# Second attention half: transposes directly behind the scores, products with values last, VectorE's rests in front of the next logits

### What does this kernel compute?

```python
def dsa_block(start, q, k, v, q_idx, k_idx, w_idx, k_top):
    ...
    score = jnp.where((s[None, :] <= t[:, None])[None], score, -jnp.inf)
    _, idx = lax.top_k(score, k_top)
    ...
    logits = jnp.einsum('bqhd,bqkhd->bhqk', qb, kg) * (D_HEAD ** -0.5)
    logits = jnp.where(sel_ok[:, None], logits, -jnp.inf)
    p = jax.nn.softmax(logits, axis=-1)
    return jnp.einsum('bhqk,bqkhd->bqhd', p, vg)

def hybrid_mixer(h, w_in, b_gate, w_branch_sb, w_branch_dsa, w_out, k_top):
    ...
    o_sb = lax.map(lambda st: stick_breaking_block(st, q_sb, k_sb, v_sb), starts)
    o_ds = lax.map(lambda st: dsa_block(st, q_ds, k_ds, v_ds, q_ix, k_ix, w_ix, k_top), starts)
    ...
    merged = gate_sb * (o_sb @ w_branch_sb) + gate_ds * (o_ds @ w_branch_dsa)
    return merged @ w_out
```

### What does the change do?

From step 66 on (`SECOND_HALF`), TensorE runs the first list of a step's products behind the transposes instead of in front of them. VectorE runs the rests of job j-3 in front of the logits of job j; before, it ran those of job j-2 behind the logits of job j. The rests of the values and the scaling of a pair of heads move one step later on VectorE, and with them the rounding of the scaled pair on ScalarE and its rest on GpSimd. The arithmetic is the same.

```diff
--- before.py
+++ after.py
@@ -124,6 +124,7 @@
 JOBS = [(t, H * t + h, i) for t in (SB, DS) for h in range(H) for i in BLOCKS]
 NJ = len(JOBS)
 Z_END = list(itertools.accumulate(len(ZCH[i]) for _, _, i in JOBS))
+SECOND_HALF = NJ // 2 + 2
 NZ_SB = Z_END[NJ // 2 - 1]
 RELOAD = [NJ // 2 + 6 + 10 * p_ for p_ in range(4)]
 PAIR_AT = [NJ // 2 + 16 * (p_ + 1) + 4 for p_ in range(3)] + [NJ + 1]
@@ -683,7 +684,7 @@
                             pool.wait_ge(or_hi, p + 1)
                             pool.tensor_tensor(o_lo[:, p, :], o_raw[0][:], o_hi[:, p, :].bitcast(F32), ALU.subtract).then_inc(or_lo, 1)
                     for p in range(3):
-                        if j == PAIR_AT[p]:
+                        if j == PAIR_AT[p] + 1:
                             pool.wait_ge(op_hi, p + 1)
                             pool.tensor_tensor(o_lo[:, 4 + p, :], o_pair[p][:], o_hi[:, 4 + p, :].bitcast(F32), ALU.subtract).then_inc(op_lo, 1)
 
@@ -831,8 +832,9 @@
                 for j in range(NJ + 5):
                     if j < NJ:
                         scores(j)
-                    for k, slots in PRODUCTS[j][0]:
-                        product(k, slots)
+                    if j < SECOND_HALF:
+                        for k, slots in PRODUCTS[j][0]:
+                            product(k, slots)
                     for n, kt in FILL[j][0]:
                         project(n, kt)
                     if 2 <= j < NJ + 2:
@@ -843,6 +845,9 @@
                         turn_sums(PAIR_AT.index(j))
                     for n, kt in FILL[j][1]:
                         project(n, kt)
+                    if j >= SECOND_HALF:
+                        for k, slots in PRODUCTS[j][0]:
+                            product(k, slots)
                     for k, slots in PRODUCTS[j][1]:
                         product(k, slots)
 
@@ -1227,6 +1232,8 @@
                         stick(j - 1)
                     if j > NJ // 2 and j % 16 == 0:
                         reciprocals((j - NJ // 2) // 16 - 1)
+                    if j > SECOND_HALF and j - 3 < NJ:
+                        rest_weights(j - 3)
                     if j < NJ and JOBS[j][0] == DS:
                         logits(j)
                     if j < NJ + 5:
@@ -1235,15 +1242,16 @@
                     due += SEARCH[j][0]
                     while spent < due:
                         spent += next(search, 1e9)
-                    if 2 <= j < NJ + 2:
+                    if 2 <= j < SECOND_HALF:
                         rest_weights(j - 2)
                     for k in (OUT_AT[j - 1] if j else ()):
                         if k >= 4 * H:
                             add_bottom(k)
-                    if j % NB == 4 and j // NB + 1 < 2 * H:
-                        rest_values(j // NB + 1)
-                    if j in PAIR_AT:
-                        scale_pair(PAIR_AT.index(j))
+                    late = int(j > SECOND_HALF)
+                    if (j - late) % NB == 4 and (j - late) // NB + 1 < 2 * H:
+                        rest_values((j - late) // NB + 1)
+                    if j - late in PAIR_AT:
+                        scale_pair(PAIR_AT.index(j - late))
                     if j < NJ + 5:
                         for n in ENDS[j][1]:
                             rest(n)
```

### What did one profiled run look like?

How to read it: one execution, slowest core, us unless ns; L and a number is a source line. 1 busy time by engine, 2 the same in 40 slices (tenths; PEclk the granted TensorE clock), 3 DMA queues, 4 the chain that set the end, 5 groups by cost and what they waited for, 6 DMA issues and landing times. The chain is left out here.

```text
span 1745.0 us, 23454 instructions
## 1 busy us (share of the span) xinstructions
PE 1638.4 (94%) x8360; PEld 1384.4 (79%) x8360; DVE 1245.4 (71%) x1966; ACT 851.5 (49%) x1650; POOL 539.7 (31%) x332
## 2 busy tenths in 40 slices
PE   4999899999999999889889999989999999999997
PEld 4889888799877777777777878768888878888885
DVE  5287798888988989687873435785454548777878
ACT  5266555555445545576751133555555543333334
POOL 1111254555434435321102450475545510000000
PEclk6999999999999999998989999999999999999999
DMA  4564434344233233355304443243444365443434
GB/s 172 155 194 124 128 120 134 108 137 114 89 106 107 92 106 107 91 134 135 86 1 163 139 169 121 72 158 133 145 149 174 136 229 217 157 159 131 169 138 103
DMA packets 101372, 231.23 MB, mean 133 GB/s; under 512 B 11192, under 2 KB 25848, under 8 KB 101256
## 3 DMA queue, kind: packets, MB, share of 16 engines
q1 hardware_dynamic: 100680, 227.64, 40.7%
q0 software_dynamic: 576, 2.10, 0.7%
HBM read 155.83 MB, written 73.86 MB: 132 GB/s over the span
## 5 line engine op out<-in xcount | busy, mean ns | idle before, releaser
L710 PE MATMUL bk<-x_hi,w_hi 128*128 128x512 f32 (+2 forms) x832 | 308.7, 371 | 1.2 <-PEq L353 1.2
L710 PE MATMUL bk<-x_lo,w_hi 128*128 128x512 f32 (+2 forms) x832 | 299.3, 360 | 0.0
L710 PE MATMUL bk<-x_hi,w_lo 128*128 128x512 f32 (+2 forms) x832 | 298.5, 359 | 0.0
L666 POOL TENSOR_TENSOR pt_lo<-a_buf,pt_hi 128x512 fp32r<-128x512 f32 (+3 forms) x104 | 138.4, 1347 | 193.0 <-ACT pt_hi L930 192.8
L334 POOL TENSOR_TENSOR w_lo<-w_raw,w_hi 128x1024 fp32r<-128x1024 f32 x53 | 130.4, 2460 | 190.9 <-ACT w_hi L330 190.7
L1087 DVE TENSOR_SCALAR_CACHE_REDUCE counted<-sc,small 128x272 uint8<-128x272 f32 (+6 forms) x217 | 182.5, 891 | 0.9
L1674 PE MATMUL bank<-v_hi,f_hi 128*128 128x512 f32 x448 | 174.3, 389 | 0.0
L1674 PE MATMUL bank<-v_hi,f_lo 128*128 128x512 f32 x448 | 174.3, 389 | 0.0
L1674 PE MATMUL bank<-v_lo,f_hi 128*128 128x512 f32 x448 | 174.3, 389 | 0.0
L710 PEld LDWEIGHTS bk<-x_hi,w_lo 128*128 128x128 f32 x832 | 158.5, 191 | 17.6
L710 PEld LDWEIGHTS bk<-x_hi,w_hi 128*128 128x128 f32 x832 | 159.1, 191 | 16.1 <-issue 1.3
(11 more groups left out here) (228 smaller groups left out, 3861.0 us busy)
## 6 DMA issues: line engine op xcount, KB each, us to landing
w_raw<-w_units SPq DMA_DIRECT2D x57, 512.0 KB, 3.7
f_raw<-f_d SPq DMA_DIRECT2D x28, 1024.0 KB, 5.0
u_raw<-w_units SPq DMA_DIRECT2D x32, 512.0 KB, 4.8
f_d<-f_s SPq DMA_DIRECT2D x64, 256.0 KB, 2.2
b<-w_units SPq DMA_DIRECT2D x16, 1024.0 KB, 8.3
f_d<-c SPq DMA_DIRECT2D x48, 256.0 KB, 2.1
k_hi<-k_d SPq DMA_DIRECT2D x32, 260.0 KB, 5.6
k_lo<-k_d SPq DMA_DIRECT2D x32, 260.0 KB, 6.1
```

Of the source, the lines that this page charges most:

```text
L666: pool.tensor_tensor(pt_of(pt_lo, j, tiles), raw, pt_of(pt_hi, j, tiles).bitcast(F32), ALU.subtract).then_inc(sb_lo, 1)
L710: mm = pe.matmul(pj[b][:, 0:c1 - c0], w[:, s, kt, :], a[:, kt, c0:c1], start=kt == 0 and k == 0, stop=kt == KT - 1 and k == 2)
```

### What were the times without the change?

| | |
|---|---|
| median of three runs | 1745.53 us |
| profiled execution, its own time | 1746.8 us |
| span in its trace | 1745.0 us |
| granted TensorE clock, mean | 0.972 |
| TensorE matmuls busy | 1638.4 us (94%) |
| TensorE weight loads busy | 1384.4 us (79%) |
| VectorE busy | 1245.4 us (71%) |
| ScalarE busy | 851.5 us (49%) |
| GpSimd busy | 539.7 us (31%) |

### Did it help?

Run time went up by 0.96%.

| | before | after |
|---|---|---|
| median | 1738.42 us (5 runs, 1737.89 to 1750.38) | 1758.76 us (5 runs, 1754.13 to 1761.64) |
| ratio | | 1.0096 (95% interval 1.0058 to 1.0135) |
| span in the trace | 1745.0 us | 1759.7 us |
| first logits to first output projection | 723.2 to 918.3: 195.1 us | 723.0 to 932.9: 209.9 us |

The kernel is slower by 0.96%, some 17 us. The ratio is not that of the two medians, which lie 20.3 us apart; the means are 1742.04 and 1758.79 us, and their ratio is 1.0096. (The three runs ahead of the prediction had a median of 1745.53 us; with the two that were added it is 1738.42.) The two spans differ by 14.7 us, and the stage from the first logits to the first output projection by 14.8 us: all of it lies in the second attention half.

The account below looks back on a forecast made before the run. The prediction took the ring between TensorE, VectorE and ScalarE, none at its limit, to set the second attention half's pace. From 1745.5 us, -5 for VectorE's order and +6.4 for TensorE's gave +1.4, so 1747 us, range 1737 to 1757.

Parts of the forecast that it names:

- This step of the prediction: Second attention half, TensorE's moved products: rounding waits for them, 0.5 and 0.3 us later in two steps per head, +6.4 us.
- the term of -5 us for VectorE's order: Second attention half, VectorE: adds and value rests fill waits, 0.3 to 0.4 us in two places per head, 8 heads.
- its strongest way to the other side: Late value and pair-sum rests hold turn banks, transposes stall 2 us per head: 1763 us; slower by over 1%: 0.10.
- the same place: VectorE: rests behind logits j now come in front of logits j+1, so the order hardly changes; no size of its own.

### Why the prediction held for TensorE's half of the change and failed for VectorE's

The prediction said 1747 us, range 1737 to 1757, most likely a change within 1%; it gave +6.4 us for TensorE's order and -5 us for VectorE's. The kernel took 1758.76 us, 1.8 us above the range, and 0.96% (0.58 to 1.35) more than the kernel before: some 17 us instead of 1.4. Whether the change is over 1% the runs don't decide.

Below, a step is one of the eight blocks of a head, and its length goes from the start of one block's logits on VectorE to that of the next. A head at full clock is one in which the granted clock was 1.00 throughout. In three of the heads a pair of earlier heads is scaled; the others are called plain.

**The main cause: the rounding of a turned block starts later.** ScalarE may not overwrite a buffer of turned weights before the product that reads it has ended. In the four steps of eight that the change touches, this is the very product that was moved behind the transposes. So putting the transposes first can't start a rounding earlier; in the two steps in which a block of two or three groups is turned it starts later, since the first group is no longer rounded while the others are transposed. TensorE's order alone made the kernel 0.41% slower (0.22 to 0.60), about 7 of the 17 us and the largest single share, and a plain head at full clock 0.77 us longer (21.71 against 20.94). The rounding in the larger of the two steps started 0.60 us later after the logits (1.99 against 1.39 us). That this delay is the cause, and not the order as such, was shown in the old kernel: with nothing changed but that ScalarE waits for the last group before it rounds the first, a head took 21.70 us, and the time rose by 0.64% (0.38 to 0.91).

**This step of the prediction held.** It gave +0.5 us and +0.3 us for the two steps, nothing for the two steps with one group, +6.4 us in all. Measured: +0.60 and +0.38 us between logits, of which 0.2 us come back in the steps behind; with products moved in those two steps alone the ratio was 1.0044, with the other two alone a head took 21.04 us against 20.94.

**What failed is the term of -5 us for VectorE's order.** The prediction let the adds and the rests of the values fill waits, at no price. VectorE's order alone cost 0.30% (0.12 to 0.49), about +5 us, so this term had the wrong sign and was off by 10 us. A plain head lost only 0.25 us by it (21.19 against 20.94); the heads with a scaled pair lost 1.35 us in their steps 1 to 8 (20.08 against 18.73). Three things stood against the term:
- An add in front of rests does fill a wait in some steps (3 to 4: 1.33 us instead of 1.83), but elsewhere those rests are what the next product waits for. That product began 0.79 us after the start of the rests in either order, and with the add in front the rests started 0.94 us ahead of the logits of step 1 instead of 1.51. Steps 1 to 2 took 1.79 us instead of 1.22; with the adds put back behind the rests they took 1.22 again. The prediction looked at the waits in which the adds fit and not at who waits for the rests behind them.
- In the three heads in which a pair is scaled, the late rests of the values keep a PSUM bank that the next transposes need, and these wait 1.28 us for them each time (3.8 us in all); the step in which they wait took 3.65 us instead of 2.06. The prediction had this as its strongest way to the other side, in every head and at 16 us. It was there, in three heads only.
- The reciprocals came to stand in front of rests that were ready, and wait for the last exponent: 0.90 us where the adds are behind the rests, 0.44 us in the changed kernel. The prediction called VectorE's order the same place and overlooked that whatever runs first in a step changes sides. The Trainium skill states the rule behind this in PSUM — Partial Sum Buffer, section Engine vs sequencer instructions: the queues of ScalarE, VectorE and GpSimd are strictly first in, first out. The trace agrees: rests that followed directly on logits before started only behind the reciprocal that waited 0.90 us.

The first point was shown by a run of its own. The second and third are read from the traces, as no run changed only the rests of the values or only the reciprocals. With the adds put back behind the rests, VectorE's order still cost 0.23% (0.07 to 0.38), so most of its loss may lie in the second and third point; the intervals overlap too much to share it out.

**What stays open.** The two halves alone make 0.41% + 0.30% = 0.71%, and together they made 0.96%; with intervals of 0.2 points to either side for each half and 0.4 for both, the times alone don't show a difference. The heads at full clock do. In a plain head, steps 1 to 8 took 17.17 us before, 17.94 with TensorE's order, 17.78 with VectorE's, 18.76 with both (0.77 + 0.61 = 1.38, against 1.59). In a head with a scaled pair they took 18.73, 19.38, 20.08 and 21.35 us (0.65 + 1.35 = 2.00, against 2.62). So the halves make each other worse, mostly in the three heads with a scaled pair; through which wait, no run tells. The clock is a part that can't be separated: the granted clock over the stage was 0.91 before and 0.89 after. With one level at half of full speed that is (1 - 0.91) x 195.1 x 2 = 35 us at the low level against (1 - 0.89) x 209.9 x 2 = 46 us. Two equal heads with VectorE's order took 21.75 us at a mean clock of 0.92 and 21.18 at 1.00, so 0.6 us for 3.5 us of low clock; two with the products moved in two steps took 24.70 us at 0.85 and 21.72 at 1.00, so 3.0 us for 7.4. The 11 us more would then cost 2 to 4 us (an estimate). Whether the longer waits brought the lower clock or chance did, no run here tells.

### What carries over to other kernels?

- When work is moved behind something so that a consumer can start sooner, list every wait of that consumer, and not only the one that the move serves. Here the consumer also waited for the moved work itself, through a shared buffer.
- A consumer that takes its input group by group loses its overlap when a single wait for later work is put in front of its first group. One line that adds the same wait to the old kernel tells whether that is the cost.
- When a step of an in-order queue is shifted, write out the old and the new order of one period, with the rare instructions in it: those that come once in two heads changed sides unseen.

### What did the runs show that was not expected?

- The granted clock falls in single stretches inside the stage, and not at the same places from one profile to the next: the second head had a mean clock of 1.00 in the kernel before and 0.92 with TensorE's order alone, the third head 0.87 and 1.00. By windows of the changed kernel, TensorE had matmuls in work for 9.48 of the 10.20 us that it spent at the lower level.

```profile
773.30:783.50 10.20, 9.48 (x38) 8.38 (x39) 5.73 (x18) 4.00 (x9) 0.00 (x0) 0.50 0.59 124
```

  0.50 is half of full speed; the Trainium skill, in TensorE: Matmul & The Clock Gate, Part 1, names the two levels as 1.2 and 2.4 GHz, and the trace agrees with its 0.50 and 1.00. In these 10.20 us only 38 matmuls ran, while the 20.94 us of an undisturbed head before the change held 131. Low stretches in one execution and not in another therefore hide costs of 1 us per head in the total, which heads at full clock show.
- A stage length from one profile misled: with TensorE's order alone the stage was 196.1 us at a granted clock of 0.94, 1.0 us over the 195.1 us before at 0.91, while the time over ten runs was 7 us over.
